# Who makes the low parts of the up units in the first expert job: VectorE or GpSimd

**Profile.** One profiled execution on the slowest core, in us unless ns is written; L12 is line 12 of the kernel. 1 busy time (PEld: TensorE's weight loads), 2 busy tenths in 40 slices (PEclk: granted clock), 3 DMA queues, 4 the chain that ended last, 5 costly groups with the idle time before them and its releaser, 6 DMA issues. The chain is left out here.

```text
span 3320.5 us, 54212 instructions
## 1 busy us (share of the span) xinstructions
PE 2677.2 (81%) x17712; PEld 2138.8 (64%) x17712; DVE 1443.3 (43%) x2143; ACT 963.9 (29%) x1407; POOL 697.1 (21%) x498
## 2 busy tenths in 40 slices
PE   3677576998668999966876759986669999999997
PEld 2436565786446778743564658855458888888885
DVE  3237464214422212133363741244235666666664
ACT  2222031222313312121221202223124444444452
POOL 1101020343212434321110104432102211111220
PEclk8888687999779999987986869988758999999998
DMA  3101010222101222210010102221104555554551
GB/s 127 38 13 39 3 52 2 89 90 76 62 26 64 96 89 89 83 45 32 20 34 14 39 15 88 88 76 52 38 13 147 191 196 171 163 178 160 191 191 70
DMA packets 72212, 269.53 MB, mean 81 GB/s; under 512 B 8224, under 2 KB 8480, under 8 KB 71328
## 3 DMA queue, kind: packets, MB, share of 16 engines
q1 hardware_dynamic: 71680, 264.29, 23.9%
q10 hardware_dynamic: 288, 2.10, 0.2%
HBM read 264.26 MB, written 2.10 MB: 80 GB/s over the span
## 5 line engine op out<-in xcount | busy, mean ns | idle before, releaser
L403 POOL TENSOR_TENSOR w_lo<-raw,w_hi 128x1024 fp32r<-128x1024 f32 x230 | 554.8, 2412 | 1856.5 <-POOLq L402 1856.5
L952 ACT ACTIVATE w_hi<-raw 128x1024 fp32r<-128x1024 f32 x490 | 511.5, 1057 | 757.6 <-ACTq L951 756.9
L462 PE MATMUL ps<-h_hi,w_lo 128*128 128x512 f32 x1152 | 478.4, 415 | 80.7 <-PEq L472 45.7
L464 PE MATMUL ps<-h_hi,w_hi 128*128 128x512 f32 x1152 | 468.5, 407 | 0.0
L463 PE MATMUL ps<-h_lo,w_hi 128*128 128x512 f32 x1152 | 467.6, 406 | 0.0
L1563 DVE TENSOR_TENSOR w_lo<-raw,w_hi 128x1024 fp32r<-128x1024 f32 x260 | 347.1, 1335 | 88.3 <-DVEq L1562 88.0
L601 PE MATMUL ps<-AR 64*64 64x64 f32 x4992 | 232.3, 250 | 132.9 <-PEq L727 51.2
L495 PE MATMUL ps<-B_lo,w_hi 128*128 128x320 f32 x1232 | 335.5, 347 | 0.0
L462 PEld LDWEIGHTS ps<-h_hi,w_lo 128*128 128x128 f32 x1152 | 225.8, 196 | 153.8 <-issue 102.0
L601 PEld LDWEIGHTS ps<-AR 64*64 64x64 f32 x4992 | 211.3, 161 | 148.3 <-issue 146.8
L494 PE MATMUL ps<-B_lo,w_lo 128*128 128x160 f32 x1232 | 300.9, 244 | 0.0
(11 more groups left out here) (358 smaller groups left out, 4311.1 us busy)
## 6 DMA issues: line engine op xcount, KB each, us to landing
raw<-wst SPq DMA_DIRECT2D x490, 512.0 KB, 3.3
C<-cst SPq DMA_DIRECT2D x1, 2285.5 KB, 9.0
X<-x_t SPq DMA_DIRECT2D x1, 2048.0 KB, 14.7
AR<-mem_t ACTq DMA_DIRECT2D x2, 1024.0 KB, 5.1
out_t<-AR SPq DMA_DIRECT2D x1, 2048.0 KB, 6.3
wsmall<-wsm SPq DMA_DIRECT2D x1, 448.0 KB, 14.9
tD<-pos SPq DMA_DIRECT2D x1, 256.0 KB, 10.1
vecs<-vec SPq DMA_DIRECT2D x1, 99.0 KB, 14.5
```

Source lines behind the costliest of these rows:

```text
L403: nc.gpsimd.tensor_tensor(w_lo[:, s, :], raw[:, s, :], w_hi[:, s, :].bitcast(F32), ALU.subtract).then_inc(pool_own, 1)
L462: mm(acc, wlo, xhi, start=start, stop=False)
L464: return mm(acc, whi, xhi, start=False, stop=stop)
L952: nc.scalar.activation(w_hi[:, s, :], raw[:, s, :], ACT.Copy).then_inc(to[s], 1)
```

**Timings so far.**

- time, median of three: 3326.26 us
- profiled execution, its own time: 3322.27 us
- its span in the trace: 3320.5 us
- mean granted TensorE clock: 0.875 of full speed
- TensorE matmul busy: 2677.2 us (81%)
- VectorE busy: 1443.3 us (43%)
- ScalarE busy: 963.9 us (29%)
- GpSimd busy: 697.1 us (21%)
- first expert job in the trace: about 2495.7 to 2549 us

**Task.**

```python
def swiglu(h, w_gate_up, w_down):
    gate, up = jnp.split(h @ w_gate_up, 2, axis=-1)
    return (jax.nn.silu(gate) * up) @ w_down

def moe_ffn(h, router, w_gate_up, w_down):
    ...
    for e in range(N_EXPERTS):
        y = y + combine[:, e:e + 1] * swiglu(hf, w_gate_up[e], w_down[e])
    return y.reshape(B, S, D)
```

**Patch.** In the first expert job the low part of every odd slot, which holds an up unit while the gate and up units pass, moves from VectorE to GpSimd. GpSimd makes it at the head of its round, ahead of the product. ScalarE announces the high part of those slots on `hi_full`, for which GpSimd waits, and no longer on `hi_dve`. The even slots stay on VectorE. The later jobs keep their code.

```diff
             def hidden(x, ups=False):
                 for f in range(FT):
+                    if ups:
+                        rest((2 * f + 1) % RING)
                     pool.wait_ge(silu_pool, 1).then_inc(silu_pool, -1)
                     pool.wait_ge(low_pool, 1).then_inc(low_pool, -1)
                     nc.gpsimd.tensor_tensor(hid[f % 2], gu[f % 2], low[f % 2], ALU.mult).then_inc(pool_own, 1)
...
-            hidden(hh[0])
+            hidden(hh[0], ups=True)
             hidden(hh[1])
...
                 for f in range(FT):
                     high(2 * f % RING, hi_dve)
                     silu(f)
-                    high((2 * f + 1) % RING, hi_dve)
+                    high((2 * f + 1) % RING)
                     hidden(hh[0], f)
...
                     gate(f)
                     rest(2 * f % RING)
                     up(f)
-                    rest((2 * f + 1) % RING)
```

More of the change, by code:

```diff
@@ L431, in lows, with hidden @@
                 pool.wait_ge(pool_own, 2).then_inc(pool_own, -2)
-            def hidden(x):
+            def hidden(x, ups=False):
                 for f in range(FT):
+                    if ups:
+                        rest((2 * f + 1) % RING)
                     pool.wait_ge(silu_pool, 1).then_inc(silu_pool, -1)
```

**Outcome.** New time over old: 1.0069, so slower.

The kernel with the change takes 3348.42 us, median of three executions (3342.96 to 3354.57), against 3326.26 us: 22.2 us more, a ratio of 1.0069 with a 95% interval of 1.0055 to 1.0083. The forecast was 3351 us, with a range of 3345 to 3359. The profiled execution is the shortest of the three, 3342.96 us, with a span of 3341.1 us.

What follows compares the result with a forecast made beforehand. The prediction took VectorE to bound the kernel in the first expert job, TensorE behind it. A round 2.4 us longer, ten rounds on, gave about +24 us, plus 1 us for the clock: 3351 us, range 3345 to 3359.

Steps and rivals of the forecast that it cites:

- the rounds: First expert job: a round of 7.6 us against 5.23, 2.4 us more; ten rounds on, about +24 us.
- the gather: After the first job's loop: last two units and GpSimd's last remainders end behind the gather's own work; nothing counted.
- This closed chain: First expert job: product, ScalarE's copy, next two high parts, GpSimd's next low part wait in a loop; round 7.6 us.
- the 1.58 us of the low part: VectorE's round in the first job: the change takes this low part and about 0.44 us of handover away, leaving 3.2 us.
- The two handovers: In the new round's chain: together about 0.6 us, estimated from gaps of 0.41 and 0.44 us.
- The clock within the job: TensorE in eleven rounds: longer gaps between units may lower its clock, at worst about 13 us more; 1 us taken.
- The other side: First job: four ready slots let ScalarE run ahead, round falls to TensorE's 4.4 us, about 3317 us; faster 0.03.

**Why the prediction was right.**

It was right in direction and cause, and near in size: 25 us more were forecast, and the stretch in question lost 22.6 us. Two of its terms were off, the rounds by 2.9 us too much and the gather by 1.5 us too little, and partly cancelled. That the median came within 3 us of the forecast is partly luck, as the three executions with the change lie between 3342.96 and 3354.57 us.

**The cause.** The change puts GpSimd's low part of a weight unit ahead of the product silu(gate) x up in GpSimd's order. The product is waited for by ScalarE's copy, behind that copy stand ScalarE's next two high parts, and GpSimd's next low part needs the second of these. This closed chain is the main cause: it sets the round of the first expert job: 7.28 us with the change against 5.24 us before. Over the job, with the gather behind it, that makes 22.6 us between the first silu of the first and of the second job (93.10 against 70.48 us), and the kernel is 22.2 us slower. It was shown from three sides, by runs beside which the kernel before took 3323.83 us. With GpSimd's low part made twice the kernel took 3375.73 us, and each round grew by 2.52 us, the full length of the second one (2.35 us and a handover of 0.18 us). With only ScalarE's copy moved one round later, the work and GpSimd's order as in the change, the loss shrank to at most 0.17% (3327.41 against 3323.83 us; ratio 0.9998 to 1.0017). With the product ahead of the low part on GpSimd it shrank to 9 us (3333.14 against 3323.83 us). The kernel before with the copy late ran in 3326.19 us, so the late copy is not a gain of its own that hides the loss.

The Trainium skill, in PSUM — Partial Sum Buffer, section "Engine vs sequencer instructions", has the queues of ScalarE, VectorE and GpSimd as strict FIFO. The trace agrees: in the change ScalarE idles 3.86 us ahead of its copy, while the high parts behind it in its order wait too, and the first of them starts 0.35 us after the copy's end.

**What bounded the job before.** The prediction named VectorE, from rounds of 5.23 us filled by two sums, two low parts and handovers. The trace bears that out as far as it goes: VectorE's instructions and handovers add up to the whole round. And with the chain cut by the late copy on top of the change, the first three rounds, in which VectorE's one low part took only 1.23 to 1.64 us, took 4.11 to 4.16 us. In the change itself VectorE was idle 4.10 us a round, and no time was gained by that, as the chain had become longer than VectorE's round. One size was misread: the 1.58 us of the low part that was moved are not its own price. GpSimd's product had started 0.02 us before it and held it up, by about 0.36 us, as the last section shows.

**The round, term by term.** From the start of the product to the end of the second high part 4.59 us were forecast, measured 4.21 us (2521.70 to 2525.91). The missing 0.38 us are nearly all at the silu. Before, it waited 0.25 us beyond the end of the high part for VectorE's sum of the gate:

```profile
2518.52 0.34 ACT L923 ACTIVATE tB<-tB 128x160 f32<-128x160 f32 x1 [0.25 <-ACTq L966]
```

With the change the sum is there long before, and the silu starts 0.10 us before the recorded end of the high part (2524.12 against 2524.22). This step carried over a wait that the change removes. GpSimd's low part was forecast at 2.40 us and took 2.37. The two handovers were put at 0.6 us and were 0.18 + 0.52 = 0.70. The sum is 7.28 where 7.6 us were forecast.

**From rounds to the end.** Forecast were +24 us at the eleventh silu, which frees the bank that the gather needs; it was +21.15 us (73.93 against 52.78 us from first to eleventh silu). That bank is indeed what the gather waits for: its matmuls go on 0.32 us after the end of this silu, before (2550.63) as after (2569.11). Against that, nothing was counted for the gather and the start of the second job, and they cost 1.5 us more: the second job's first silu came 19.17 us after the eleventh (2568.47 to 2587.64), before 17.70 us (2549.97 to 2567.67). Most of it is the clock. Most of the gather ran at the lower level, 1.2 GHz, in both kernels (granted clock 0.50 in 2555 to 2560 us before and in 2570 to 2580 us after). But before, the clock was back at the upper level for the second job's first unit (0.98 in 2564.0 to 2566.3 us), and after, it came back only in the middle of it (0.65 in 2583.0 to 2586.3 us): that unit took 3.22 us (2583.02 to 2586.24) where it took 2.13 us (2564.14 to 2566.27), 1.1 of the 1.5 us.

**The clock within the job.** The fear was that gaps between units lower TensorE's clock, at a worst cost of 13 us; 1 us was taken. The clock did fall, to 0.52 in 2520 to 2530 us (about the lower level, 1.2 GHz), and came back:

```profile
2520.00:2530.00 10.00, 9.51 (x41) 8.87 (x40) 2.47 (x4) 2.92 (x5) 5.33 (x7) 0.52 0.47 160
2550.00:2560.00 10.00, 6.39 (x46) 5.80 (x45) 2.21 (x3) 3.02 (x5) 5.32 (x8) 1.00 0.42 145
```

The round hardly differs: 7.28 us at the lower level (products at 2521.70 and 2528.98) and 7.32 us at the upper one (2551.45 and 2558.77). At the upper level TensorE waits for weights, at the lower one it fills the same round with work (9.51 of 10 us). Two rounds between them took 7.58 and 7.60 us (products at 2536.27, 2543.85 and 2551.45), but no clock is shown to be behind that. In the first, ScalarE idled 0.71 us ahead of its second high part, not 0.41, with TensorE at the upper level and done with its work; the kernel before has such a gap at 2530.04 us too, with the granted clock at 1.00. In the second, GpSimd's low part came 0.3 us late, also at 1.00. So within the job the clock is no cause. The 1 us taken for it came close to the 1.1 us at the second job's first unit, but for another reason and in another place, which is luck.

**The other side.** The way to a faster kernel was that four ready slots let ScalarE run ahead and the chain does not close. It closed in the first round. With ScalarE's copy one round late on top of the change it does come about for three rounds: the silus are 4.11 to 4.16 us apart (2498.87, 2502.98, 2507.09, 2511.25). After that GpSimd, busy or handing over all the time, holds them to about 5.24 us.

**What to carry to other kernels.**

Before work moves to an engine with idle time, look at what stands behind it in that engine's order and who waits for that. Idle time ahead of an instruction that waits for a chain is not free: here GpSimd was idle for 2.76 us a round, and 2.53 us more work made the round 2.52 us longer. If the work has to move, put it behind the instruction that others wait for, or let the waiting copy run one round late, and sum the new loop with the waits that it removes and the ones that it brings. Here both took back more than half of the loss and neither gained: 3333.14 and 3327.41 us, against 3323.83 us with the work left on VectorE.

**What the runs showed of the hardware.**

GpSimd and VectorE hold each other up on elementwise operations with two inputs in SBUF. VectorE's low part took 1.22 to 1.23 us in all eleven rounds of the change, where the chain keeps the two apart, but 1.75 us (with the product first) and 2.72 us (with the copy late) when issued during GpSimd's, each time ending 1.09 us after GpSimd's end; GpSimd's took 2.37 and 2.39 us in these overlaps. The other way round, GpSimd's product took 0.95 us, not 0.53, when issued during VectorE's low part with the copy late. A sum out of PSUM that lay wholly inside GpSimd's low part (2527.07 us in the change) took 0.49 us as ever. So in the run with the copy late the move saved VectorE next to nothing: its one low part of 2.72 us stands for the two before, 1.22 and 1.58 us.

The same shows in the kernel before, and in the 1.58 us themselves:

```profile
2520.99 0.52 POOL L438 TENSOR_TENSOR tC<-tB,tD 128x160 f32<-128x160 f32 x1 [3.11 <-POOLq L437]
2521.94 0.76 POOL L427 TENSOR_TENSOR B_hi<-tC,B_hi 128x32 fp32r<-128x32 f32 x1 [0.43 <-POOLq L426]
```

VectorE's low part, issued at 2521.01 during this product, ends at 2522.59, 1.08 us after the product's end (2521.51). GpSimd's small operation at 2521.94, issued during that low part, takes 0.76 us; in the change, where nothing of VectorE's with two inputs in SBUF runs beside it, it takes 0.26 us (2522.66).

The Trainium skill, in SBUF — State Buffer, section "Who interferes with whom", says that a VectorE instruction with two SBUF inputs contends with a GpSimd instruction that reads SBUF, that this contention is an exclusive lock on the shared port pair, and that the order of issue decides who blocks. The traces agree: each time the one issued later is the one that is stretched, and 1.09 us behind the other's end is nearly the whole 1.22 us. This also accounts for most of the loss that was left with the product ahead of the low part on GpSimd: 0.52 us in each round of 5.77 us. That it would be a round of 5.25 us without it is a sum, not a run.
